# Odd mixer of a two-block kernel: tap products, first rotations and the clearing on GpSimd in another order

## The edit

The list of side products is put in another order. The two tap products (`k7`) go from unit 6 to unit 0, ahead of the `wt` transposes, and their turns (`k7t`) from unit 7 to unit 2. Two of the eight `wt` move from unit 1 to unit 2, and one `v` product from unit 2 to unit 3. The four first rotations go from units 7, 7, 8 and 9 to units 6, 6, 7 and 7. TensorE's wait for the S5 tables is put on the first `k7` as well. On GpSimd the clearing of `Tm` goes behind the four cosine products.

```diff
-    beside = {0: some("wt", 0, 1, 2, 3), 1: some("wt", 4, 5, 6, 7), 2: some("v", 0, 1), 3: some("v", 2, 3), 4: some("in", 0, 1), 5: some("in", 2, 3),
-              6: some("k7", 0, 1), 7: some("k7t", 0, 1) + some("rot1", 0, 1), 8: some("uq", 5) + some("rot1", 2), 9: some("rot1", 3) + some("kn", 2), 10: some("swap", 1),
+    beside = {0: some("k7", 0, 1) + some("wt", 0, 1), 1: some("wt", 2, 3, 4, 5), 2: some("k7t", 0, 1) + some("wt", 6, 7) + some("v", 0),
+              3: some("v", 1, 2, 3), 4: some("in", 0, 1), 5: some("in", 2, 3), 6: some("rot1", 0, 1), 7: some("rot1", 2, 3),
+              8: some("uq", 5), 9: some("kn", 2), 10: some("swap", 1),
...
                     elif what == "k7":
+                        if i == 0:
+                            pe.wait_ge(wv_ready, 1)
...
             pool.wait_ge(odd_done, side_done("in", 3))
-            g.memset(Tm.rearrange("p j g h -> p (j g h)"), 0.0).then_inc(prepared, 1)
-            pool.wait_ge(prepared, 12)
             for i in range(4):
                 c = slice(8 * i, 8 * i + 8)
                 pool.wait_ge(odd_done, side_done("rot1", i))
                 g.tensor_tensor(s_in[:, c, :], s_in[:, c, :], ct[:, c, :], ALU.mult).then_inc(s5_cosines, 1)
+            g.memset(Tm.rearrange("p j g h -> p (j g h)"), 0.0).then_inc(prepared, 1)
+            pool.wait_ge(prepared, 12)
             pool.wait_ge(side_freed["dve"], side_evicted("k7t", 1))
```

## The program it belongs to

```python
def odd_mixer(h, pos, w_in, ...):
    u, c_q, c_kv, k_rope = split_cols(h @ w_in, ODD_SIZES)
    y_c = s5_group(u, lam_re, lam_im, log_step, b_re, b_im, c_re, c_im, d_skip, w_glu, b_glu)
    y_d = mla_group(c_q, c_kv, k_rope, pos, q_norm, w_uq, kv_norm, w_ukv)
    return jnp.concatenate([y_c, y_d], axis=-1) @ w_out

def s5_group(u, ...):
    bu = jnp.einsum('bsgh,gph->bsgp', ug.astype(jnp.complex64), b_bar)
    _, state = lax.associative_scan(s5_combine, (a_el, bu), axis=1)   # s = a_bar * s + bu, complex
    y = jnp.real(jnp.einsum('bsgp,ghp->bsgh', state, cm)) + d_skip * ug
    y = jax.nn.gelu(y.reshape(bsz, s, S5_WIDTH))
    return y * jax.nn.sigmoid(y @ w_glu + b_glu)

def mla_group(...):                 # per head and query block of 128
    p = masked_softmax(sc * scale, chunk_causal_mask(start, s))
    return jnp.einsum('bhqk,bkhe->bqhe', p, vf)
```

## Baseline

| what | value |
|---|---|
| median of three runs | 2832.86 us (2832.37 to 2833.55) |
| the profiled execution's own time, and its span | 2831.94 us, 2830.1 us |
| PE (TensorE matmul) busy | 2754.7 us, 97% |
| DVE (VectorE) busy | 1356.8 us, 48% |
| POOL (GpSimd) busy | 1360.1 us, 48% |
| ACT (ScalarE) busy | 849.2 us, 30% |
| chain that ended last | PE 85%, DVE 10%, ACT 2%, issue 1%, POOL 1% |

### Its profile

One profiled execution on the slowest core, in us unless ns is written; L12 is line 12 of the kernel. 1 busy time (PEld: TensorE's weight loads), 2 busy tenths in 40 slices (PEclk: granted clock), 3 DMA queues, 4 the chain that ended last, 5 costly groups with the idle time before them and its releaser, 6 DMA issues.

```text
span 2830.1 us, 36750 instructions
## 1 busy us (share of the span) xinstructions
PE 2754.7 (97%) x14588; PEld 2158.7 (76%) x14588; DVE 1356.8 (48%) x2229; ACT 849.2 (30%) x1588; POOL 1360.1 (48%) x1110
## 2 busy tenths in 40 slices
PE   7999999999999999999999999999999989999998
PEld 5888777777888877677798666788788745788886
DVE  4421556676556222434945766623725866511113
ACT  3011433331131134322325344232133235222222
POOL 2444323334445754458766644844545433744443
PEclk8999999999999999999999999999999999999999
DMA  6212223223421222123321212232333331332322
GB/s 254 67 46 67 68 68 97 68 71 101 134 78 60 63 73 74 56 75 126 119 75 60 70 50 75 81 101 86 94 97 95 118 80 51 99 95 87 101 87 76
DMA packets 241718, 243.76 MB, mean 86 GB/s; under 512 B 5344, under 2 KB 228448, under 8 KB 240928
## 3 DMA queue, kind: packets, MB, share of 16 engines
q1 hardware_dynamic: 240256, 237.89, 26.3%
q0 software_dynamic: 1312, 3.80, 0.5%
HBM read 233.16 MB, written 7.34 MB: 85 GB/s over the span
## 4 chain that ended last, share of the span: by engine, by line
PE 85%; DVE 10%; ACT 2%; issue 1%; SPq 1%; POOL 1%; DMA 0%; DVEq 0%; ACTq 0%; POOLq 0%
PE psum L959 23%; PE psum L961 22%; PE psum L960 22%; PE psum L1230 4%; PE psum L1209 1%; PE psum L1166 1%; DVE columns L2738 1%; PE psum L1185 1%; PE psum L1512 1%; PE psum L1165 1%; POOL columns L3464 1%; PE psum L1234 1%; PE psum L1532 1%; SPq L794 1%; DMA columns<-in_w_ada 0%
## 5 line engine op out<-in xcount | busy, mean ns | idle before, releaser
L959 PE MATMUL psum<-columns,columns 128*128 128x512 f32 (+1 forms) x3464 | 1338.2, 386 | 12.0 <-DVE columns L2489 3.4
L961 PE MATMUL psum<-columns,columns 128*128 128x512 f32 (+1 forms) x3464 | 1263.1, 365 | 0.0
L960 PE MATMUL psum<-columns,columns 128*128 128x512 f32 (+1 forms) x3464 | 1261.7, 364 | 0.0
L3464 POOL TENSOR_TENSOR columns<-columns,columns 128x512 fp32r<-128x512 f32 (+1 forms) x676 | 905.0, 1370 | 471.8 <-ACT columns L1920 403.0
L3458 POOL TENSOR_TENSOR columns<-columns,columns 128x512 fp32r<-128x512 f32 x388 | 418.9, 1111 | 895.7 <-PE psum L961 749.5
L959 PEld LDWEIGHTS psum<-columns,columns 128*128 128x128 f32 x3464 | 654.4, 189 | 185.8 <-issue 68.7
L960 PEld LDWEIGHTS psum<-columns,columns 128*128 128x128 f32 x3464 | 654.8, 189 | 121.3 <-issue 24.5
L961 PEld LDWEIGHTS psum<-columns,columns 128*128 128x128 f32 x3464 | 653.5, 189 | 111.7
L1920 ACT ACTIVATE columns<-columns 128x1024 fp32r<-128x1024 f32 (+2 forms) x154 | 136.7, 935 | 172.1 <-PE psum L961 165.8
L2738 DVE SCALAR_TENSOR_TENSOR columns<-columns,columns,columns 128x256 f32<-128x256 f32 x224 | 151.6, 731 | 0.0
L2720 DVE SCALAR_TENSOR_TENSOR columns<-columns,psum 128x512 f32<-128x512 f32 x80 | 54.8, 685 | 188.5 <-PE psum L1230 183.7
(11 more groups left out here) (436 smaller groups left out, 2668.0 us busy)
## 6 DMA issues: line engine op xcount, KB each, us to landing
columns<-in_w_merge SPq DMA_DIRECT2D x32, 1024.0 KB, 7.0
columns<-in_w_in SPq DMA_DIRECT2D x22, 1024.0 KB, 5.3
columns<-in_ev_w_in SPq DMA_DIRECT2D x22, 1024.0 KB, 5.3
columns<-in_ffn_gate SPq DMA_DIRECT2D x22, 1024.0 KB, 5.4
columns<-in_ffn_up SPq DMA_DIRECT2D x22, 1024.0 KB, 5.3
columns<-in_w_ada SPq DMA_DIRECT2D x18, 1024.0 KB, 5.4
columns<-in_ffn_down SPq DMA_DIRECT2D x16, 768.0 KB, 4.7
columns<-in_ffn_down SPq DMA_DIRECT2D x16, 640.0 KB, 4.2
```

The lines of the kernel that those rows point to most:

```text
L959: mm(dst, weights(0, k), moving(0, k), start=start and k == 0, stop=False)
L960: mm(dst, weights(0, k), moving(1, k), start=False, stop=False)
L961: last = mm(dst, weights(1, k), moving(0, k), start=False, stop=stop and k == k_tiles - 1)
L3464: last = g.tensor_tensor(low[:, c], raw[:, c], high[:, c].bitcast(F32), ALU.subtract)
```

## Timing with the edit

Change in run time: +0.17%.

The changed kernel took 2836.38 us (median of 20 runs, 2834.08 to 2840.35) against 2831.98 us of the kernel before (20 runs). The medians lie 4.4 us apart. The ratio on record is 1.0017 with a 95% interval of 1.0011 to 1.0023, about 4.8 us: within the bound of 0.2%, but clear of the measurement's noise and to the slow side. The profiled execution took 2838.17 us, with a span of 2836.4 us.

A forecast was written before the change was run, and what follows sets the result against it. The odd mixer's chain was taken to run through TensorE until the first rotation, then VectorE's rotations and scans. Terms 0.3 + 2.5 - 1.5 gave about 1 us more, so 2834 us, range 2829.5 to 2837.5.

The forecast's parts named there:

- the list's cost to VectorE: Odd mixer, first rotation to unit 10: gains and unit 7's softmax nearly cancel, so VectorE reaches unit 10 about 0.3 us later.
- the clearing: GpSimd, right behind the last cosines: it holds up one VectorE multiplication from SBUF, charged at 2 to 3 us.
- the return at the roped query: Second cosines come earlier against the roped query, whose multiplication took 3.17 us beside them: perhaps 1.5 us back.
- TensorE's work: Odd mixer up to the first rotation: work mostly exchanged between units, first rotation starting half a microsecond earlier.
- The waits put at 0.9 us in unit 2: TensorE, unit 2: added transposes and tap turns each wait for the copy two places back, estimated at 0.9 us.

## Looking back

### Why the prediction was right, and where it went wrong

The prediction was no change by the bound of 0.2%, on the slow side: 2834 us, 2829.5 to 2837.5. The kernel took 2836.38 us, 1.0017 times the time before (1.0011 to 1.0023). The time lay in the range, and the direction was that of the sum. But the sum, about 1 us more, was less than a quarter of the 4.4 us measured, and three of its terms were wrong: the list's cost to VectorE (0.3 us), the clearing (2.5) and the return at the roped query (1.5). That the range held is in part luck: the list put unit 10 off by 4.7 us where 0.3 stood, a return of 2.6 us where 1.5 stood paid part of that back, and the range was 8 us wide.

**Main cause of the outcome.** GpSimd's clearing of the tap table, one instruction of 3.51 us moved behind the cosines, fell on VectorE's full stretch: a softmax scaling (the weights of a unit times one over their sum) beside it took 4.20 us. With the clearing put back alone the scaling took 0.76 us, and the odd mixer's stretch from the exponential table's load to the first output product fell from 68.90 to 65.48 us (63.39 before): 3.4 of the 5.5 us. The same move made in the old list cost 5.0 us of the same stretch, so the shares depend on the order of counting, but the clearing is the larger one in both. Cut into eight instructions at the same place, the clearing held the scaling to 1.67 us only. The prediction named this mechanism, one multiplication from SBUF held, and charged 2 to 3 us; it was undersized.

The Trainium skill, page GPSIMD Engine Reference, section "8. Key points", says that GpSimd shares its SBUF interfaces with VectorE and contends with operations in a 2-port mode or with two SBUF inputs. This case's traces agree in part: the scaling from SBUF to SBUF took 4.20 us beside the clearing (in which mode it ran no trace shows), and a subtraction of two SBUF tiles 1.67 us beside the cosines, while a multiplication with one operand in PSUM took 0.69 us beside the first of them (one behind the held scaling of the old list took 3.53 us and ended with it). But two SBUF inputs were not enough: beside the pieces of the clearing, which reads nothing, such a subtraction took 0.69 us.

**TensorE's work, right.** Moving the tap products into the time of ScalarE's table load, and two transposes and the turns into a full unit 2, was reckoned to bring the first rotation half a microsecond earlier; it came 0.6 us earlier after the table load (29.81 against 30.41 us). The waits put at 0.9 us in unit 2 were 0.31 and 0.25 us.

**The list's cost to VectorE, wrong.** The step "VectorE reaches unit 10 about 0.3 us later" failed. With the clearing back in its old place, unit 10's maxima began 51.34 us after the table load against 46.61 us before, 4.7 us later; the late clearing adds 3.4 us to that in the changed kernel (54.76 us). Two rotations in each of two units put three cosines back to back on GpSimd (4.16 us), which held a scan to 2.17 us (1.23 before); the fourth rotation needs a bank that VectorE frees only behind that scan, so TensorE stood 4.13 us, and its granted clock fell from 1.00 to 0.50 (2.4 to 1.2 GHz). The three groups of matmuls that follow took 1.12, 1.55 and 4.36 us in place of 0.66, 0.88 and 2.84, 2.7 us more, and were now the chain. The sum had no term for the clock: I had counted VectorE's work and taken TensorE's as free. With the rotations back in their units and the rest of the list changed, the clock stayed at 1.00 there, unit 10's maxima began 47.05 us after the load, 0.4 us later than before, and the stretch from the first rotation on took 33.30 us, close to the 32.98 before. So it was the drawing together of the rotations that the 0.3 us left out.

**The return at the roped query, undersized.** I expected 1.5 us back because the second cosines would no longer stand against the roped query. Its two operations fell from 3.17 and 1.62 us to 0.69 each: 3.4 us. Of that 2.6 us came back on the way from unit 10's maxima to the first output product (16.78 us before, 14.14 in the changed kernel). The rest did not show: in that stretch the chain now ran through TensorE's matmuls, at the full clock of 1.00. In the kernel before with only its last two rotations drawn together, unit 10 came 2.7 us later and the same 2.6 us came back (63.49 against 63.39 us).

So the sum that the traces show is 4.7 + 3.4 - 2.6 = 5.5 us, in place of 0.3 + 2.5 - 1.5. The list alone, reckoned at about a microsecond of gain, cost 2.1 us. What remains open: of these 2.1 us about 1.0 stayed when the rotations went back. Of that, 0.7 us lies before the first rotation, beside a new wait of 0.86 us, and 0.6 behind unit 10, where the granted clock was 0.61 behind a wait of 2.48 us and had been 1.00 behind one of 2.50; 0.3 was gained between. Which of the early items costs the 0.7 us no run shows. How much of the list's 4.7 us is the clock and how much the waits ahead of it was not taken apart beyond the 2.7 us of longer matmuls. By time alone the runs' intervals, about 0.2% wide, overlap; the shares are read from one trace of each kernel. The rows that two kernels have in common repeat to some hundredths of a microsecond, and the clock fell behind the wait of 4.13 us in all three traces that have it.

### What to carry to other kernels

In this kernel one GpSimd instruction of 3.51 us held a VectorE scaling to about 4 us in both lists, and eight short ones in its place to 1.67 us. So look where a long GpSimd instruction will fall: it belongs beside an idle VectorE, or beside operations that it does not hold (here a subtraction and a scan beside the clearing's pieces), or it can be cut into short ones. What counted here was the length of one instruction, not GpSimd's total. When work for an engine at its limit is drawn together, look at what the engine that feeds it does meanwhile: here TensorE's longest gap among the rotations grew from 2.2 to 4.1 us, its granted clock halved, and it became the chain. A list that puts items earlier gains only what the next bank's release allows: the first rotation came 0.6 us earlier, the fourth waited 4.13 us for its bank.

### What was not expected of the hardware

- The granted clock changes between executions at the same wait. In the later GLU products TensorE waits 2.05 to 2.06 us in every profile; the eight matmuls behind it then took 3.67 us in three profiles (among them the kernel before) and 5.36 to 5.37 us in four (among them the changed kernel, with a granted clock of 0.69 there). It fell in kernels with the old list and with the new one, so these traces do not put these 1.7 us down to the change, though they are in the profiled execution of the changed kernel.
- A scan on VectorE is held by GpSimd as well: 2.17 us beside the third of three cosines, 1.23 us without. Beside the pieces of the clearing it was not: 1.22 us.
- Cutting the clearing into eight made it only 0.55 us longer (4.06 against 3.51 us).
